# A 64-byte start for the region of a_hi, a_lo and the mixer's tensors in a hybrid encoder layer

**Profiler page.** One profiled execution on the slowest core, in us unless ns is written; L12 is line 12 of the kernel. 1 busy time (PEld: TensorE's weight loads), 2 busy tenths in 40 slices (PEclk: granted clock), 3 DMA queues, 4 the chain that ended last, 5 costly groups with the idle time before them and its releaser, 6 DMA issues.

```text
span 2714.6 us, 46083 instructions
## 1 busy us (share of the span) xinstructions
PE 2683.8 (99%) x14692; PEld 2341.6 (86%) x14692; DVE 1417.0 (52%) x2376; ACT 1125.0 (41%) x1963; POOL 382.3 (14%) x285
## 2 busy tenths in 40 slices
PE   8999999999999999999999999999999999999998
PEld 7999999999988887888878887888888888788887
DVE  6666643443346765444436666444444676544443
ACT  5555432222245554333335555433324555433332
POOL 3111111110011112111011111111101111211101
PEclk9999999999999999999999999999999999999999
DMA  5322322223332223333342222333343222333334
GB/s 183 94 59 61 102 78 85 81 81 98 122 110 67 80 66 93 95 94 99 114 143 83 74 73 78 93 97 97 100 133 119 70 78 66 93 97 93 100 113 139
DMA packets 136837, 258.08 MB, mean 95 GB/s; under 512 B 15776, under 2 KB 15808, under 8 KB 136528
## 3 DMA queue, kind: packets, MB, share of 16 engines
q1 hardware_dynamic: 136368, 248.59, 30.9%
q0 software_dynamic: 384, 8.44, 0.9%
HBM read 245.16 MB, written 18.14 MB: 97 GB/s over the span
## 4 chain that ended last, share of the span: by engine, by line
PE 96%; DVE 1%; issue 1%; ACT 1%; POOL 0%; DMA 0%; ACTq 0%; SPq 0%; POOLq 0%; DVEq 0%
PE ps L362 29%; PE ps L364 29%; PE ps L363 29%; PE ps_u L272 1%; PE ps_s L251 1%; PE ps_o L285 1%; PE ps_u L273 1%; PE ps_o L287 1%; PE ps_o L286 1%; PE ps_k L262 1%; PE ps_u L236 0%; DVE h_lo L708 0%; PE ps_s L298 0%; PE ps_s L299 0%; DMA xres<-x_t 0%
## 5 line engine op out<-in xcount | busy, mean ns | idle before, releaser
L362 PE MATMUL ps<-h_hi,w_hi 128*128 128x512 f32 (+1 forms) x3040 | 1091.8, 359 | 12.4 <-DVE h_lo L708 10.1
L703 DVE TENSOR_TENSOR w_lo<-w_raw,w_hi 128x512 fp32r<-128x512 f32 x864 | 670.5, 781 | 805.4 <-ACT w_hi L603 803.3
L364 PE MATMUL ps<-h_hi,w_lo 128*128 128x512 f32 (+1 forms) x3040 | 1071.8, 353 | 0.0
L363 PE MATMUL ps<-h_lo,w_hi 128*128 128x512 f32 (+1 forms) x3040 | 1070.9, 352 | 0.0
L603 ACT ACTIVATE w_hi<-w_raw 128x512 fp32r<-128x512 f32 x864 | 538.0, 627 | 680.7 <-PE ps L364 480.9
L362 PEld LDWEIGHTS ps<-h_hi,w_hi 128*128 128x128 f32 x3040 | 572.2, 188 | 87.5 <-issue 9.0
L364 PEld LDWEIGHTS ps<-h_hi,w_lo 128*128 128x128 f32 x3040 | 572.6, 188 | 73.4
L363 PEld LDWEIGHTS ps<-h_lo,w_hi 128*128 128x128 f32 x3040 | 572.9, 188 | 69.0 <-issue 1.4
L362 PE MATMUL ps<-a_hi,w_hi 128*128 128x512 f32 (+1 forms) x1200 | 431.4, 359 | 3.5 <-DVE w_lo L703 2.2
L364 PE MATMUL ps<-a_hi,w_lo 128*128 128x512 f32 (+1 forms) x1200 | 429.1, 358 | 0.0
L363 PE MATMUL ps<-a_lo,w_hi 128*128 128x512 f32 (+1 forms) x1200 | 428.7, 357 | 0.0
(11 more groups left out here) (128 smaller groups left out, 1989.5 us busy)
## 6 DMA issues: line engine op xcount, KB each, us to landing
w_raw<-w_all SPq DMA_DIRECT2D x868, 256.0 KB, 2.6
xres<-x_t SPq DMA_DIRECT2D x32, 256.0 KB, 2.8
y_t<-fbuf SPq DMA_DIRECT2D x24, 256.0 KB, 2.9
xres<-x_t SPq DMA_DIRECT2D x8, 288.0 KB, 5.4
y_t<-fbuf SPq DMA_DIRECT2D x8, 288.0 KB, 3.1
ret_zero<-zeros POOLq DMA_DIRECT2D x1, 2048.0 KB, 7.5
state_smp<-state_in SPq DMA_DIRECT2D x1, 512.0 KB, 5.6
state_s<-state_smp SPq DMA_DIRECT2D x1, 512.0 KB, 3.5
```

The lines of the kernel that those rows point to most:

```text
L362: pe.matmul(o, w_hi[:, ring, kk, :], hh, start=(k == 0), stop=False)
L363: pe.matmul(o, w_hi[:, ring, kk, :], hl, start=False, stop=False)
L364: last_mm[0] = pe.matmul(o, w_lo[:, ring, kk, :], hh, start=False, stop=stop)
L703: nc.vector.tensor_tensor(w_lo[:, r, :, :], w_raw[:, r, :, :], w_hi[:, r, :, :].bitcast(F32), ALU.subtract).then_inc(w_lo_ready, 1)
```

**Starting point.**

| what | value |
|---|---|
| time, median of 3 runs | 2714.56 us (2714.29 to 2717.8) |
| span of the profiled execution | 2714.6 us |
| TensorE matmuls, busy | 2683.8 us, 99% of the span |
| chain that ended last | 96% TensorE matmuls, of it 87% in the three lines of `products` |
| VectorE, ScalarE, GpSimd busy | 52%, 41%, 14% |
| granted TensorE clock in the 40 slices | 9 in tenths (90% or more) in each |
| heads of the second block: ten products of 512 columns of h_hi and h_lo, starts 866.66 to 868.97 us | 0.231 us from start to start |

**Computes.**

```python
q, f, i, g = jnp.split(rmsnorm(x) @ w_in, ...)        # 1024 -> 4 * 1024
fg = lb + (1 - lb) * sigmoid(f);  k = 1 - fg;  logf = log(fg)
o, state = chunked_scan(_gla_chunk, state, (q, k, i, logf), 64)
x = x + (rmsnorm(o) * silu(g)) @ w_out                # 1024 -> 1024
gate, up = jnp.split(rmsnorm(x) @ w_gu, 2)            # 1024 -> 2 * 2816
x = x + (silu(gate) * up) @ w_down                    # 2816 -> 1024
```

**Change tried.** Ahead of a_hi the running offset is rounded up to a multiple of 64 bytes. What is placed before stays where it is. The tensors before a_hi take 416 bytes in small pieces after fbuf, six and a half times 64, so a_hi, a_lo and every tensor of `mixer` start 32 bytes further on. The row of one tile in a_hi and a_lo is 2,304 bytes, a multiple of 64, so each tile of them moves from 32 bytes behind a multiple of 64 to a multiple of 64. No instruction is added or taken away.

```diff
     eps, _ = place("eps", [P, 1])
 
+    at[0] = -(-at[0] // 64) * 64
     a_at = at[0]
     a_hi, a_mid = place("a_hi", [P, FT, T0], F32R)
     a_lo, a_end = place("a_lo", [P, FT, T0], F32R)
```

**Effect.** The kernel needs nearly the same time, 0.16% less.

The change took the kernel from 2715.06 us (median of 20 runs, 2713.18 to 2717.8) to 2710.91 us (median of 20 runs, 2709.13 to 2713.97), a ratio of 0.9984 with a 95% interval of 0.9978 to 0.9990. It is faster, by 4.15 us, and not by the 17 us that were forecast. The profiled execution after has a span of 2711.3 us.

The account below looks back on a forecast made before the run. TensorE's matmuls were taken to bound the kernel everywhere. 2,160 products of a_hi and a_lo at 7.6 ns each were to take off 16.5 us, with nothing counted from the recurrence, giving 2698 us, range 2687 to 2716 us.

Parts of the forecast that it names:

- the 17 us that were forecast: Whole kernel: the forecast gain, from 16.5 us off the 512-column products of a_hi and a_lo, leading to 2698 us.
- What bounds the kernel: Whole kernel: TensorE bounds it everywhere, matmuls busy 99% of the span and 96% of the chain; only their pace counts.
- That the products of a are slower than those of h because of their place: Output projection, 512 columns: 0.2343 us with a against 0.2267 with h, set apart by a's start 32 behind a multiple of 64.
- I take the 7.6 ns for the price of that start, and the change takes it away: 512-column products of a: starting 32 bytes behind a multiple of 64 costs 7.6 ns each; 2,160 of them give 16.5 us.
- within 0.2%: Whole kernel: the outcome that the time stays within 0.2% of before, chance 0.28; faster 0.67, slower 0.05.
- That 288-column products gain nothing: First block: h and a both make 152 products in 20 us, so short products were assumed to hide the start; no gain.
- the theory: Products of a: their start 32 bytes behind a multiple of 64 makes them slower than those of h, 7.6 ns each.
- I count on nothing from it: Where the recurrence is woven in: some 2,300 products might gain 4.3 ns each, an estimated 10 us, left out of the sum.

**Why the prediction was wrong.**

**The main cause.** The pace of a product goes with the distance, by 256 bytes, between the start of its moving operand (the activations that stream through TensorE) and that of its weights, and the change went from one of the slow distances to another. a_hi and a_lo began 160 bytes (by 256) behind w_hi and w_lo, and begin 192 behind them after it; 512-column products took 234.3 ns and take 233.3. With the region 64 bytes further on than in the change, at the remainder of the weights, they took 226.7 ns and the kernel 2698.5 us, against 2714.85 before. With the region still there and the weights alone moved by 64 bytes it took 2735.5 us, at 233.3 ns for the products of h as well. The 288-column products and the order of the steps in that kernel are those of the same distance after the change too. Moving weights and activations together was not tried, so the distance is the reading that fits the 512-column products of all eight kernels, and no run has isolated it.

**What bounds the kernel: right.** TensorE's matmuls were said to be the whole path. They are 96% of the chain before and after, and the time moved with the pace of the products: 2,160 products x 7.6 ns = 16.5 us for the region at the weights' remainder, where 16.35 us were measured.

**That the products of a are slower than those of h because of their place: right.** The prediction read 0.2343 us against 0.2267 us off the timeline and ruled out shape, clock and waits. With a at the weights' remainder both are at 226.7 ns.

**"I take the 7.6 ns for the price of that start, and the change takes it away": this step failed.** The prediction took the 7.6 ns by which a 512-column product of a is slower than one of h for the price of starting 32 bytes behind a multiple of 64. Its term of 2,160 x 7.6 ns = 16.5 us came to 2,160 x 1.0 ns = 2.1 us. The start before was 32 behind a multiple of 64 and the better operand lay on one, and from these two points I made a threshold at 64. But h lay as well on a multiple of 128, and at the same remainder by 256 as the weights; the trace of before could not tell these apart, and the remainders, which can be worked out from the sizes in `place`, would have named them as rivals. The new start was at 64 of 256 and h at 128, so it was never the place at which h had been timed. A multiple of 128 is not the rule either: a start at a multiple of 256 left 233.3 ns and 2711.72 us. That the time still fell, and stayed within the stated 2687 to 2716 us, was luck as far as this step goes: the new distance happens to be 1 ns better than the old one. The ratio of 0.9984 is the outcome "within 0.2%", which had been given a chance of 0.28.

**That 288-column products gain nothing: wrong, by little.** The prediction saw that in the first block the products of h and of a ran alike, 152 in 20 us, and let them gain nothing. They stood against the theory and deserved more weight. Each product of that block is cut in two, and the second half starts 1,152 bytes on, 128 by 256, so they alternate between two distances. They run at 133.3 ns with the pair 0 and 128 and at 132.2 ns with 64 and 192. With 160 and 32, the pair of a before the change, they ran at 133.3 ns in the down projection and at 134.4 in the output projection, a difference that the rows read for the prediction did not show. In the first block's down projection the change took them from 133.3 to 132.2 ns: 1,056 x 1.1 ns = 1.2 us, nearly a third of the gain.

**The heads, "I count on nothing from it": a gain, of 0.7 to 0.8 us for each of three blocks.** In the heads, where the recurrence is woven into the input projection, the prediction read a pace of 0.231 us and put its possible gain at nothing in the sum. That pace is no steady one. After each interruption by the recurrence h's products go through steps such as 233, 236, 224, 231, 236, 228, 232 ns until they reach 227, 227, 226; after the change they enter the same sequence some steps further along. Moving the mixer's tensors alone made these steps shorter too (0.6 to 0.7 us per block), but the kernel's time with that, 2713.68 us against 2714.85, is within its interval of no change. What sets the gain of the heads stays open.

**The sum of the 4.15 us.** From the traces: down projections 2.4 us (1.2 of it by 288-column products), heads of three blocks 2.2 us, output projections of three blocks 0.4 us, 5.0 us together; this one pair of profiles shows 3.3 us, as after the change the first block's heads took 1.4 us more, nearly all of it among the first loads, and its output projection 0.25 us more, with a longer wait for a_lo.

**What stays open.** The runs show which distances are fast, not what happens inside. That the weights of the next product are read while the moving operand of the present one streams, and that both reads get in each other's way, would fit, as moving either of them changes the pace, but no run shows it. The section "SBUF: two separate sides" of the page "SBUF — State Buffer" in the Trainium skill says that on the engines' side only the port pair shared by VectorE and GpSimd causes contention, and that TensorE never waits on anyone. The traces agree as far as they go: gate and up keep 226.7 ns in all kernels with h at the weights' remainder, and the down projection with a there has the same at a DMA share of 0.48. The section "Wait — 56ns, not 53.3ns?" of the page "TensorE: Matmul & The Clock Gate" in the Trainium skill gives 215.7 ns from start to start for back-to-back matmuls of 512 columns at the full clock. The fp32r products here, each with a weight load of its own, don't reach it: no stage's mean step comes under 226.7 ns.

**What to carry to other kernels.**

Where TensorE is bound by its own stream, compare the time from start to start of equal products that read different tensors: a share of 99% busy hides a gap of 3%, and here an offset moved by 96 bytes closed it. Before an alignment is made the reason for such a gap, work out the remainders of the moving operand and of the weights by 64, 128 and 256 and list all of them in which the fast and the slow tensor differ; then try the place that the fast one has and not merely a round one. Here both at the same remainder by 256 was the best of five distances (226.7 to 234.3 ns); distances other than these were not tried.

**What the runs showed of the hardware.**

- An fp32r product of 512 columns costs 226.7, 228.9, 233.3, 234.3 or 233.3 ns at distances of 0, 64, 128, 160 and 192 bytes by 256 between moving operand and weights, at a granted clock of 1.00. Moving the weights alone by 64 bytes cost 37 us of 2698.
- With the weights moved, the products took on the pace, the steps and the 288-column pace (132.2 ns) of the distance 192 that a had after the change.
- Larger remainders did not show in the long products: a_hi and a_lo are 50,688 bytes apart and h_hi and h_lo 18,432, their tiles alternate by 256 within 512, and both have 226.7 ns at distance 0.
- The steps from start to start of 512-column products form cycles of three to nine products, as 231, 234, 235, 233, 232, 237, 238 ns, that go on unchanged through a stage. The same distance can have two cycles with one mean (233, 233, 234 and 231, 236, 231, 236, 231, 235, both 233.3 ns).
- The order is not the same for short products: at 288 columns, with the two distances 64 and 192 in turn, a product took 132.2 ns, less than the 133.3 with 0 and 128. With 160 and 32 the mean was 133.3 ns in one stage and 134.4 in another of the same kernel, so the distance alone does not always give it.
